# Half of w_down loaded during the attention, the sample rows last in the output layers, and LN1's affine part of four tiles on GpSimd

**Trace summary.** How to read it: one execution, slowest core, us unless ns; L and a number is a source line. 1 busy time by engine, 2 the same in 40 slices (tenths; PEclk the granted TensorE clock), 3 DMA queues, 4 the chain that set the end, 5 groups by cost and what they waited for, 6 DMA issues and landing times.

```text
span 1300.4 us, 22701 instructions; the slowest of 8 cores (1279.8 to 1300.4 us)
## 1 busy us (share of the span) xinstructions
PE 1068.7 (82%) x6998; PEld 542.6 (42%) x6998; DVE 578.9 (45%) x1442; ACT 370.1 (28%) x567; POOL 514.5 (40%) x640
## 2 busy tenths in 40 slices
PE   2688899999339989887533399998999899989995
PEld 1345455433215555454411144444444444444442
DVE  0242334334636878778646500475037602760022
ACT  0122222222005656655511222021321132213200
POOL 5274555121003344345211166132763276316622
PEclk9798899999669999999567699998999999999997
DMA  9889965975245668674389988122872278107401
GB/s 145 132 132 160 146 105 105 192 162 137 80 101 145 165 146 194 180 202 121 96 213 190 208 140 139 33 82 81 145 131 98 73 137 148 58 35 118 83 33 49
DMA packets 99357, 163.90 MB, mean 126 GB/s; under 512 B 12604, under 2 KB 54844, under 8 KB 98216
## 3 DMA queue, kind: packets, MB, share of 16 engines
q0 software_dynamic: 31952, 74.24, 36.4%
q1 hardware_dynamic: 64976, 79.79, 22.1%
q10 hardware_dynamic: 2312, 8.41, 1.6%
HBM read 196.74 MB, written 39.88 MB: 182 GB/s over the span
## 4 chain that ended last, share of the span: by engine, by line
PE 60%; DMA 14%; DVE 8%; SPq 6%; issue 5%; POOL 3%; ACT 2%; POOLq 1%; DVEq 0%; ACTq 0%
PE pp L1615 18%; PE pp L1642 17%; PE pp L571 9%; PE pp L547 5%; PE pp L1588 4%; DMA arenaX<-w_in 2%; DMA arenaZ<-GS 2%; DMA vp<-arenaY 2%; SPq L1212 2%; PE pp L1260 2%; DMA arenaY<-FSC 2%; SPq L1192 2%; DMA OB<-arenaX 1%; DMA arenaY<-c_cs 1%; ACT arenaX L1337 1%
## 5 line engine op out<-in xcount | busy, mean ns | idle before, releaser
L571 PE MATMUL pp<-arenaX,arenaY 128*128 128x512 bf16 (+2 forms) x1080 | 251.2, 379 | 21.9 <-DMA arenaX<-w_in 10.7
L1615 PE MATMUL pp<-arenaY 128*128 128x512 bf16 x1024 | 235.1, 389 | 13.1 <-ACT arenaY L1698 13.1
L1642 PE MATMUL pp<-arenaX,arenaY 128*128 128x512 bf16 x1024 | 223.1, 379 | 2.2 <-POOL arenaY L1866 2.2
L1866 POOL TENSOR_TENSOR arenaY<-arenaY 128x512 bf16<-128x512 f32 x128 | 132.4, 1035 | 100.3 <-ACT arenaY L1715 100.3
L571 PEld LDWEIGHTS pp<-arenaX,arenaY 128*128 128x128 bf16 x1080 | 99.6, 100 | 138.4 <-issue 48.5
L1615 PEld LDWEIGHTS pp<-arenaY 128*128 128x128 bf16 x1024 | 99.4, 99 | 132.6 <-issue 24.6
L1642 PEld LDWEIGHTS pp<-arenaX,arenaY 128*128 128x128 bf16 x1024 | 99.6, 98 | 121.1 <-issue 3.1
L1337 ACT ACTIVATE arenaX<-pp,negm 128x1024 bf16<-128x1024 f32 x96 | 107.1, 1116 | 135.1 <-PE pp L1260 127.6
L852 POOL TENSOR_TENSOR arenaY<-arenaY 128x256 bf16<-128x256 f32 (+4 forms) x76 | 47.1, 620 | 219.7 <-DVE arenaY L752 219.4
L1715 ACT ACTIVATE arenaY<-pp 128x512 f32<-128x512 f32 x128 | 76.4, 597 | 164.4 <-PE pp L1615 132.1
L547 PE MATMUL pp<-arenaY,arenaX 128*128 128x512 bf16 x384 | 86.7, 383 | 28.7 <-DMA arenaY<-xt 24.5
(11 more groups left out here) (194 smaller groups left out, 1446.3 us busy)
## 6 DMA issues: line engine op xcount, KB each, us to landing
arenaY<-w_up POOLq DMA_DIRECT2D x64, 512.0 KB, 5.7
arenaY<-xt POOLq DMA_DIRECT2D x49, 256.0 KB, 8.1
arenaX<-VV SPq DMA_DIRECT2D x69, 130.0 KB, 3.8
arenaX<-w_down POOLq DMA_DIRECT2D x8, 1024.0 KB, 15.0
arenaX<-w_in POOLq DMA_DIRECT2D x28, 256.0 KB, 16.8
arenaX<-xt POOLq DMA_DIRECT2D x26, 256.0 KB, 9.6
arenaZ<-xo SPq DMA_DIRECT2D x11, 512.0 KB, 4.3
y_p<-arenaZ ACTq DMA_DIRECT2D x11, 512.0 KB, 2.6
```

The costliest lines, as they stand in the source:

```text
L571: ins = e.matmul(out[:, c0:512], lhsT=x_t[:, c, :], rhs=wj[j][:, c, c0:512], start=c == 0, stop=c == 7)
L1615: ins = e.matmul(ps[use % 4], lhsT=wup[rk % 4][:, k % 2, c, :], rhs=x1T[:, c, :], start=c == 0, stop=c == 7)
L1642: ins = e.matmul(ps[use % 4], lhsT=hT[:, c, t * 128:(t + 1) * 128], rhs=wdn[:, c, half * 512:(half + 1) * 512], start=c == 0, stop=c == 31)
L1866: e.tensor_tensor(out=hT[:, k, :], in0=relu_t[hk % 2], in1=relu_t[hk % 2], op=ALU.mult).then_inc(s_hT, 1)
```

**Timings so far.**

| what | before |
|---|---|
| time, median of 3 runs | 1293.81 us (1291.04 to 1300.8) |
| the profiled execution's own time | 1302.06 us |
| its span (slowest core; all: 1279.8 to 1300.4) | 1300.4 us |
| PE / DVE / ACT / POOL busy, share of the span | 82 / 45 / 28 / 40 % |
| LN2's affine operation on POOL (L1875), mean of one | 2358 ns |
| w_down's blocks (L1886), from issue to landing, median | 15.0 us |

**Task.**

```python
def layer_output(x, o_att, y_ret, w_out, ln1_g, ln1_b, w_up, w_down, ln2_g, ln2_b):
    heads = jnp.concatenate([o_att.reshape(B, T, W_ATT), y_ret], axis=-1).astype(x.dtype)
    mix = jnp.einsum('bte,ed->btd', heads, w_out)          # 1024 x 1024
    x1 = layernorm(ALPHA * x + mix, ln1_g, ln1_b)
    h = jnp.square(jax.nn.relu(jnp.einsum('btd,df->btf', x1, w_up)))   # 1024 x 4096
    ffn = jnp.einsum('btf,fd->btd', h, w_down)             # 4096 x 1024
    return layernorm(ALPHA * x1 + ffn, ln2_g, ln2_b)
```

**Modification.** w_down's blocks 0 to 3 are issued in the attention, in halves 81, 85, 89 and 93, once the own tiles are projected; blocks 4 to 7 follow one to a tile in the output layers. The sample tile becomes number 16 instead of 0: four tiles are mixed ahead of up(0), round 11 mixes tile 15 and the sample tile, and the sample's up projection is woven into up(3), its down projection into round 12. For tiles 0 to 3 the two affine operations of LN1 go from DVE to POOL, and DVE's group norm of tile q + 2 is cut in two around LN1's normalization. The diff is cut to its core.

```diff
+    def load_down(e, b):
+        e.dma_start(out=wdn[:, 4 * b:4 * b + 4, :].rearrange("p c n -> p (c n)"), in_=w_down[b]).then_inc(s_wd, 16)
+
     def pool_second(e):
...
+            if H >= 81 and H % 4 == 1 and H < NH:
+
+                b = (H - 81) // 4
+                if b == 0:
+                    e.wait_ge(s_pj, place["kr", P_OWN + 15] + 1)
+                load_down(e, b)
             if H >= 66 and H % 2 == 0:
...
+    SMP = 16
+
+    def brought(rd):
+        return [4 + rd] if rd < 11 else [15, SMP] if rd == 11 else []
...
     def pe_output(e):
...
         def up(g):
-            e.wait_ge(s_x1T, 5 + 4 * g)
+            e.wait_ge(s_x1T, 4 + 4 * g if g < 3 else NQ)
...
-                if g == 0:
+                if g == 3:
                     if k == 0:
-                        e.wait_ge(s_rr, 10)
+                        e.wait_ge(s_rr, 2 * NQ)
...
-        for q in range(5):
+        for q in range(4):
             mix(q)
             gated(q + 1)
             if q:
                 x1_transposes(q - 1)
-        x1_transposes(4)
+        x1_transposes(3)
         for rd in range(16):
-            a = 5 + rd
             if rd % 4 == 0:
                 up(rd // 4)
-            if a < NQ:
-                if a == 6:
-                    e.wait_ge(s_yads, 2)
+            for a in brought(rd):
                 mix(a)
-            if a + 1 < NQ:
-                gated(a + 1)
+                if a + 1 < NQ:
+                    gated(a + 1)
             if rd == 0:
+                e.wait_ge(s_wd, 128)
+            if rd == 12:
                 down_sample()
             down(rd)
-            if a < NQ:
+            for a in brought(rd):
                 x1_transposes(a)
...
     def act_output(e):
...
-            if rd == 0:
-                ln_sd(2, 0)
-            ln_sd(2, 1 + rd)
-            if a < NQ:
+                if a < SMP:
+                    x1_bf16(a)
+            if rd == 12:
+                ln_sd(2, SMP)
+            ln_sd(2, rd)
+            for a in brought(rd):
+                if a == SMP:
+                    x1_bf16(a)
                 x1_T(a)
...
     def dve_output(e, own):
...
         def ln1(q):
...
-            own.up(layer_norm(1, q))
-            if q == 0:
-                e.wait_ge(s_lnp, 64)
-            own.hold(e)
-            own.up(e.tensor_tensor(out=yacc[q % 7], in0=yacc[q % 7], in1=ln1g_sb, op=ALU.mult))
-            own.hold(e)
-            e.tensor_tensor(out=yacc[q % 7], in0=yacc[q % 7], in1=ln1b_sb, op=ALU.add).then_inc(s_ln, 1)
+            layer_stats(q)
+            if q + 2 < NQ:
+                group_stats(q + 2)
+            if q < 4:
+                layer_norm(1, q).then_inc(s_ln0, 1)
+            else:
+                own.up(layer_norm(1, q))
+            if q + 2 < NQ:
+                group_norm(q + 2)
+            if q >= 4:
+                if q == 4:
+                    e.wait_ge(s_ln, 4)
+                own.hold(e)
+                own.up(e.tensor_tensor(out=yacc[q % 7], in0=yacc[q % 7], in1=ln1g_sb, op=ALU.mult))
+                own.hold(e)
+                e.tensor_tensor(out=yacc[q % 7], in0=yacc[q % 7], in1=ln1b_sb, op=ALU.add).then_inc(s_ln, 1)
...
     def pool_output(e, own):
...
+        def affine1(q):
+            if q == 0:
+                e.wait_ge(s_lnp, 64)
+            e.wait_ge(s_ln0, q + 1)
+            own.up(e.tensor_tensor(out=yacc[q % 7], in0=yacc[q % 7], in1=ln1g_sb, op=ALU.mult))
+            own.hold(e)
+            e.tensor_tensor(out=yacc[q % 7], in0=yacc[q % 7], in1=ln1b_sb, op=ALU.add).then_inc(s_ln, 1)
...
-        for q in range(5):
+        for q in range(4):
+            affine1(q)
             gate(q + 2)
-            for b in ((0, 1), (2, 3), (4, 5), (6,), (7,))[q]:
-                e.dma_start(out=wdn[:, 4 * b:4 * b + 4, :].rearrange("p c n -> p (c n)"), in_=w_down[b]).then_inc(s_wd, 16)
-        e.wait_ge(s_lnp, 64)
+            load_down(e, 4 + q)
```

More of the change, by code:

```diff
@@ L1156, in build @@
     vt_count = [256, 256, 128, 128] + [64] * 4 + [96] * 2
+    s_wd = sem("w_down_in")
     s_sco = sem("att_scores")
@@ L1461, in build, with finished @@
     NQ = 17
-    s_wd = sem("w_down_in")
+    SMP = 16
+    def brought(rd):
+        return [4 + rd] if rd < 11 else [15, SMP] if rd == 11 else []
+    def finished(q):
+        return q + 1 if q < 12 else 13 if q == SMP else q + 2
     s_wup = [sem("wup_in%d" % i) for i in range(4)]
@@ L1479, in build @@
     s_ln = sem("ln1_done")
+    s_ln0 = sem("ln1_normed")
     s_x1b = sem("x1_bf16")
@@ L1512, in build @@
     ln_no = {}
-    for q in range(5):
+    for q in range(4):
         ln_no[1, q] = len(ln_no)
     for rd in range(16):
-        if 5 + rd < NQ:
-            ln_no[1, 5 + rd] = len(ln_no)
-        if rd == 0:
-            ln_no[2, 0] = len(ln_no)
-        ln_no[2, 1 + rd] = len(ln_no)
+        for a in brought(rd):
+            ln_no[1, a] = len(ln_no)
+        if rd == 12:
+            ln_no[2, SMP] = len(ln_no)
+        ln_no[2, rd] = len(ln_no)
     def mix_banks(q):
@@ L1526, in tile_in @@
         def tile_in(q):
-            sl, ti = q % 2, q - 1
+            sl = q % 2
             if q >= 2:
@@ L1530, in tile_in @@
                 e.wait_ge(s_ytr, q - 1)
-            grow = ti * 128 if q else T
+            grow = q * 128 if q < SMP else T
             e.dma_start(out=ot2[sl], in_=OL[grow:grow + 128, :]).then_inc(s_ot[sl], 16)
@@ L1536, in x_in @@
         def x_in(q):
-            ti = q - 1
             if q >= 7:
@@ L1541, in x_in @@
                 e.wait_ge(s_rr, 2 * (q - 3))
-            e.dma_start(out=yacc[q % 7], in_=xo[ti * 128:(ti + 1) * 128, :] if q else xs).then_inc(s_xf[q % 4], 16)
+            e.dma_start(out=yacc[q % 7], in_=xo[q * 128:(q + 1) * 128, :] if q < SMP else xs).then_inc(s_xf[q % 4], 16)
         for q in range(2):
@@ L1577, in mix @@
             e.wait_ge(s_yT, q + 1)
-            if q == 5:
-                e.wait_ge(s_rels, 1)
             for half in range(2):
@@ L1597, in x1_transposes @@
                 cs = slice(c * 128, (c + 1) * 128)
-                if q:
+                if q < SMP:
                     ins = e.transpose(psb[7][:, cs], x1b[:, cs], identb)
@@ L1626, in down_sample @@
             e.wait_ge(s_hTs, 1)
-            e.wait_ge(s_wd, 128)
             for half in range(2):
-                e.wait_ge(s_rr, 11 + half)
                 for c in range(32):
@@ L1693, in x1_T @@
             e.wait_ge(s_x1t, q + 1)
-            if q == 0:
+            if q == SMP:
                 ins = e.activation(out=x1T_s.rearrange("p c t -> p (c t)"), in_=psb[7][:, 0:32], func=AF.Copy)
             else:
-                t = (q - 1) % 4
+                t = q % 4
                 ins = e.activation(out=x1T[:, :, t * 128:(t + 1) * 128], in_=psb[7].rearrange("p (c t) -> p c t", c=8),
@@ L1702, in y_out @@
         def y_out(q):
-            e.wait_ge(s_aff, q + 1)
-            if q:
-                e.dma_start(out=y_p[(q - 1) * 128:q * 128, :], in_=yacc[q % 7]).then_inc(s_y[q % 7], 16)
+            e.wait_ge(s_aff, finished(q))
+            if q < SMP:
+                e.dma_start(out=y_p[q * 128:(q + 1) * 128, :], in_=yacc[q % 7]).then_inc(s_y[q % 7], 16)
             else:
-                e.dma_start(out=y_s, in_=yacc[0][0:4, :]).then_inc(s_y[0], 16)
+                e.dma_start(out=y_s, in_=yacc[q % 7][0:4, :]).then_inc(s_y[q % 7], 16)
         def up(g):
@@ L1727, in act_output, with group_stats @@
             ln_sd(1, q)
+            group_sd(q + 2)
             x1_bf16(q)
-            group_sd(q + 2)
-        x1_T(4)
+        x1_T(3)
         for rd in range(16):
-            a = 5 + rd
-            if rd:
-                y_out(rd - 1)
+            if rd >= 2:
+                y_out(rd - 2)
             if rd % 4 == 0:
                 up(rd // 4)
-            if a + 1 < NQ:
-                gated_T(a + 1)
-            if a < NQ:
+            for a in brought(rd):
+                if a + 1 < NQ:
+                    gated_T(a + 1)
                 ln_sd(1, a)
[L1741 to L1744, removed]
-                ln_sd(2, 0)
-            ln_sd(2, 1 + rd)
-            if a < NQ:
+                if a + 2 < NQ:
+                    group_sd(a + 2)
+                if a < SMP:
+                    x1_bf16(a)
+            if rd == 12:
+                ln_sd(2, SMP)
+            ln_sd(2, rd)
+            for a in brought(rd):
+                if a == SMP:
+                    x1_bf16(a)
                 x1_T(a)
+            if rd == 14:
+                y_out(SMP)
+        y_out(14)
         y_out(15)
-        y_out(16)
     def dve_output(e, own):
-        def group_norm(q):
+        def group_stats(q):
             o = ot2[q % 2]
@@ L1762, in group_norm @@
             e.tensor_scalar(out=gst[:, 32:36], in0=gst[:, 25:33:2], scalar1=1e-6, scalar2=4.0, op0=ALU.add, op1=ALU.mult).then_inc(s_gvar, 1)
+        def group_norm(q):
+            o = ot2[q % 2]
             e.wait_ge(s_gsd, q + 1)
```

(61 more changed lines are left out.)

**Forecast.** The prediction took the kernel to be bound by transfers where the change acts. Its terms, -32 us ahead of up(0), +5 in the attention and +4 at round 11, sum to -23 us: from 1293.8 to 1271 us, range 1259 to 1285.

**Outcome.** The kernel now needs 0.52% less time.

| | changed kernel | before |
|---|---|---|
| time, median of 20 runs each | 1289.28 us | 1295.45 us |
| ratio, 95% interval | 0.9948 [0.9931, 0.9965] | 1 |
| the profiled execution's own time | 1290.88 us | 1302.06 us |
| its span (core 3; before core 0) | 1289.1 us | 1300.4 us |

A forecast was written before the change was run, and what follows sets the result against it.

The forecast's parts named there:

- Ahead of up(0): Stretch between the attention and the first up projection: up(0) was to start at 714 instead of 746.12 us, gaining 32 us.
- a wait of 31.46 us for a gate tile: Wait in the chain between the attention and up(0), forecast to shrink to about 6 us.
- the 25 us: Output stage ahead of up(0): removing four w_down blocks of 1.05 MB was to free about 25 us of all DMA engines.
- the sample tile's turn: Ahead of up(0): removing the sample tile was to save what lies between two LayerNorms, 12.69 us, taken as 13.
- the slower affine pair: Last tile ahead of up(0): 2.36 us an operation on GpSimd instead of 1.24 on VectorE, 2 us of latency.
- the transfers that stay: Ahead of up(0): remaining transfers still crowd the awaited tile, so up(0) was taken at 714 us instead of 710.
- The attention's end: Last 16 halves of the attention: 25 us of added transfers fill the engines, costing 5 us (0 to 12).
- late value rows: In the attention's last halves: value rows arriving late behind the added transfers may cost 5 us (0 to 12).
- Behind up(0): At round 11 two tiles are mixed, and the sample's LayerNorm, transposes and copies precede up(3): about 4 us more.
- the same work in another place: The sample's matmuls go from up(0) to up(3), claimed to be the same work; no cost of their own was forecast.

**Why the prediction was too high.**

The direction was right and the size was not: 23 us were forecast, 6.7 us measured (0.9948 of 1295.45 us). Term by term, with the measured lengths as means of the eight cores:

**Ahead of up(0), 32 us forecast, 19.1 measured. This is the step that failed.** The forecast took a wait of 31.46 us for a gate tile from the chain of waits and cut it by the 25 us of DMA time that half of w_down needs. It added 13 us for the sample tile's turn, took off 2 us for the slower affine pair, and left 4 us for the transfers that stay. The mis-sized term is the 25 us: the kernel before with the early load alone shortened this stretch by 8.7 us (85.7 to 77.0). For a wait in the chain is not idle time of the stage. In the kernel before, VectorE was at work on earlier tiles for 12.80 of the first 17.29 us of that wait, until 706.31 us, and then idle for two short pieces:

```profile
705.08 1.23 DVE L1806 TENSOR_TENSOR arenaZ<-arenaZ 128x1024 f32<-128x1024 f32 x1
711.50 0.87 DVE L1757 BATCH_NORM_STATS2 gst<-arenaZ 128x6 f32<-128x128 f32 x4 [5.20 <-DMA arenaZ<-OL]
...
725.48 0.16 DVE L1785 RECIPROCAL stats<-stats 128x1 f32<-128x1 f32 x1 [7.13 <-ACT stats L1684]
```

With the wait gone, VectorE's turns are the floor. In the changed kernel VectorE on core 3 was never idle for more than 0.46 us at a time from the first tile's statistics to its last operation ahead of up(0); on two of the eight cores it still waited for a tile's load, 1.46 and 4.41 us.

The other two terms were nearly right. The sample tile's turn was taken at 13 us and measured at 11.5 (78.1 us with the sample first, 66.6 with it last). The affine pair on GpSimd was taken at 2 us; together with the split group norm it made the stretch 1.1 us longer (77.0 to 78.1, with the early load and the sample first in both kernels). The 19.1 us are these three: 8.7 + 11.5 - 1.1.

Behind the 1.1 us stands a larger cost that no term held. With the pair put back on VectorE, and the split kept, the stretch fell from 66.6 to 60.0 us. Of these 6.6 us, 2.25 are the last tile's slower pair, the 2 us of the forecast; the rest comes because VectorE's group norm stands still beside GpSimd, 4.25 us a tile, for 2.5 us of work taken off it. That the split group norm had won about as much before is an inference: it was not tried alone. The time of the kernel with the pair on VectorE, 0.9925 of before, is not clear of the change's 0.9948.

**The attention's end, 5 us forecast, 6.6 measured.** The size was nearly right, the place was not. The forecast feared late value rows. The attention's halves kept their length (264.1 us before and 263.5 after, from its first score to its last); what came late were the attention's last stores, and the barrier behind them. With the last early block moved behind the barrier the attention's end was at 13.9 us again, against 19.7 changed and 13.1 before, and the time did not move (0.9951), since the block then delayed the tiles of the output stage.

**Behind up(0), 4 us forecast, 6.5 measured.** The forecast called the sample's matmuls the same work in another place. But with one tile fewer mixed ahead of up(0), where TensorE mostly waits, one more is mixed behind it, where TensorE seldom waits: 3.45 us of products and twice 0.45 us of transposes, by their starts in the timeline of the kernel before, 4.35 us, which no term held. TensorE's waits, from up(0) to the last down product on core 3, came to 16.8 us before and are now these (line waited for, us in all, times, longest):

```profile
PE pp L1632 <- ACT arenaY L1712: 9.2, 3, 3.9
PE pp L1618 <- ACT arenaZ L1704: 4.7, 1, 4.7
PE pp L1646 <- POOL hT_s L1906: 2.3, 1, 2.3
PE pp L1605 <- DVE arenaY L1823: 1.5, 1, 1.5
PE pp L1632 <- ACT x1T_s L1709: 0.7, 1, 0.7
```

Their sum is 18.4 us: 6.9 us are the chain through the sample's mixing and transposes ahead of up(3) (4.7, 1.5 and 0.7), which was foreseen, while the wait of 3.9 us ahead of up(3) that stood there before is gone. With the extra tile that makes about 6 us, (18.4 - 16.8) + 4.35, of the 6.5.

**The outcome, then:** 19.1 us gained ahead of up(0), 6.6 and 6.5 us given back, 6.0 net in the three parts against 6.7 in the time. The main cause that so little was left is that VectorE's own turns took the place of the transfers as the limit ahead of up(0): 25 us of transfers taken out of that stretch shortened it by 8.7 us. GpSimd beside them made these turns longer (66.6 us with the affine pair on GpSimd, 60.0 us with it on VectorE). What was paid at the attention's end and behind up(0), 13.1 us, was forecast at 9 and so ate two thirds of the gain. The gain that is left needs the early load and the sample's new place together: without the early load the changed kernel ran at 1.0035 of before, with the sample tile first at 1.0004, with both at 0.9948.

**What to carry to other kernels.**

Before a long transfer wait in a chain is counted as gain, look at what the engine behind it does during the wait; here little more than its idle time there was won, and the next floor was that engine's own pace. Work handed to GpSimd was not free for VectorE here: look at which operations of VectorE will stand beside it, and at their inputs. Work moved from a stretch in which an engine waits into one in which it seldom does costs its length (here about 4.4 us a tile), and a transfer moved ahead of a barrier can delay the stores that the barrier waits for (here by 5.8 us for one block).

**What was not expected of the hardware.**

An operation of VectorE on 128 x 4 numbers, 0.16 us by itself, lasted 2.31 us beside one of GpSimd on 128 x 1024 f32 and ended with it; of four operations on 128 x 128, 0.33 us each, the first took up to 2.44 us. Small stores to memory landed in 8.2 us instead of 1.8 us on the slowest core while 1 MB blocks were on their way through the other queue.
